# Second block's expert weights: every other chunk issued from ScalarE's queue instead of all from SyncE's

**Trace summary.** The page is one execution under the profiler, slowest core; times in us unless marked ns, Lnnn a source line. Parts: engine busy times, 40 slices in busy tenths (PEclk is TensorE's granted clock), DMA queues, the critical chain, the costliest instruction groups (busy, mean ns, idle before and its releaser), DMA issues. The chain is left out here.

```text
span 3562.6 us, 41085 instructions
## 1 busy us (share of the span) xinstructions
PE 3141.8 (88%) x16301; PEld 1980.5 (56%) x16301; DVE 1364.2 (38%) x2165; ACT 987.0 (28%) x2224; POOL 822.9 (23%) x574
## 2 busy tenths in 40 slices
PE   5999997878959999968899598887998997779998
PEld 3778885657723333326567233332776645658877
DVE  2128876774321111114664321112637743233311
ACT  3112225654131221223353211011343302432211
POOL 3333324660001101113101000000433102434432
PEclk8999999998979999989999799999999998899999
DMA  6444454433099999952302899998123133132231
GB/s 224 148 146 135 161 183 145 148 110 121 25 391 393 402 398 396 404 180 97 143 1 101 320 411 408 415 407 359 57 83 110 63 130 112 48 113 92 69 134 42
DMA packets 272074, 697.21 MB, mean 196 GB/s; under 512 B 16032, under 2 KB 62972, under 8 KB 269580
## 3 DMA queue, kind: packets, MB, share of 16 engines
q1 hardware_dynamic: 263104, 672.35, 50.0%
q0 software_dynamic: 6656, 16.78, 1.9%
q10 hardware_dynamic: 2124, 5.46, 0.4%
HBM read 647.30 MB, written 47.25 MB: 195 GB/s over the span
## 5 line engine op out<-in xcount | busy, mean ns | idle before, releaser
L608 PE MATMUL ps<-h_parts,weights_high 128*128 128x512 f32 (+3 forms) x2560 | 746.5, 377 | 29.2 <-PEq L258 17.4
L134 POOL TENSOR_TENSOR weights_low<-ring,weights_high 128x1024 fp32r<-128x1024 f32 (+1 forms) x205 | 499.4, 2439 | 713.1 <-ACT weights_high L127 703.0
L608 PEld LDWEIGHTS ps<-h_parts,weights_high 128*128 128x128 f32 (+2 forms) x2560 | 466.0, 190 | 140.6 <-POOL weights_low L134 26.4
L608 PE MATMUL ps<-h_parts,weights_low 128*128 128x512 f32 (+2 forms) x1280 | 479.8, 375 | 0.0
L1986 PE MATMUL ps<-area 128*32 128x512 f32 (+1 forms) x1632 | 286.6, 598 | 4.9 <-ACT area L2073 4.7
L608 PEld LDWEIGHTS ps<-h_parts,weights_low 128*128 128x128 f32 (+1 forms) x1280 | 242.4, 189 | 47.6 <-issue 0.8
L127 ACT ACTIVATE weights_high<-ring 128x1024 fp32r<-128x1024 f32 (+1 forms) x138 | 143.8, 1051 | 252.3 <-PE ps L608 233.2
L608 PE MATMUL ps<-weights_high,h_parts 128*128 128x512 f32 x608 | 198.1, 401 | 7.1 <-PEq L258 7.1
L2181 PE MATMUL ps<-area 128*64 128x512 f32 x816 | 182.5, 601 | 15.3 <-ACT area L2260 6.2
L1986 PEld LDWEIGHTS ps<-area 128*32 128x32 f32 (+1 forms) x1632 | 84.2, 124 | 191.9 <-issue 186.9
L1074 DVE SCALAR_TENSOR_TENSOR area<-area,param_columns 128x772 f32<-128x772 f32 x128 | 184.2, 1439 | 10.0 <-issue 0.4
(11 more groups left out here) (449 smaller groups left out, 4801.3 us busy)
## 6 DMA issues: line engine op xcount, KB each, us to landing
area<-in_moe_w SPq DMA_DIRECT2D x102, 2048.0 KB, 19.0
ring<-in_moe_w SPq DMA_DIRECT2D x54, 2048.0 KB, 19.3
weight_parts<-in_moe_w SPq DMA_DIRECT2D x36, 2048.0 KB, 21.1
ring<-in_ada_w SPq DMA_DIRECT2D x24, 2048.0 KB, 8.1
ring<-in_ssd_in_w SPq DMA_DIRECT2D x12, 2048.0 KB, 7.9
ring<-in_w_in SPq DMA_DIRECT2D x11, 2048.0 KB, 8.8
ring<-in_w_ffn_in SPq DMA_DIRECT2D x10, 2048.0 KB, 7.9
area<-x_dram SPq DMA_DIRECT2D x12, 1024.0 KB, 5.0
```

Of the source, the lines that this page charges most:

```text
L134: pool.tensor_tensor(lo, views[k][:, ks, cols], hi, ALU.subtract).then_inc(self.low_p, 1)
L608: mm = pe.matmul(out, a, b, start=start and n == 0, stop=stop and n == 2)
```

**Timings so far.**

| | us |
|---|---|
| median of three runs | 3567.05 (3565.38 to 3571.29) |
| the profiled execution | 3564.33 |
| its span, first to last instruction | 3562.6 |
| TensorE busy | 3141.8 |
| ScalarE busy | 987.0 |
| share of queue q1 in the time of the 16 DMA engines | 50.0% of the span |

**Computes.**

```python
def moe_ec(h, router_w, w1, w3, w2):
    b, T, _ = h.shape
    cap = EC_CAPACITY * T // N_EXPERTS
    logits = jnp.einsum('btd,de->bte', h, router_w, preferred_element_type=jnp.float32)
    aff = jax.nn.softmax(logits, axis=-1)
    gate, idx = lax.top_k(jnp.swapaxes(aff, 1, 2), cap)
    bidx = jnp.arange(b)[:, None, None]
    xg = h[bidx, idx]
    a = jnp.einsum('becd,edf->becf', xg, w1)
    g = jnp.einsum('becd,edf->becf', xg, w3)
    y = jnp.einsum('becf,efd->becd', jax.nn.silu(a) * g, w2)
    y = y * gate[..., None].astype(y.dtype)
    return jnp.zeros_like(h).at[bidx, idx].add(y.astype(h.dtype))
```

**Change tried.**

`Stream.load_to` is split: the body that issues one chunk becomes `Stream.load`, which takes the issuing engine. In `experts_combined` SP issues chunks 10, 12, 14, ... 94, and ScalarE issues 11, 13, 15, ... 95. ScalarE does that in each expert behind its `gathered_out(e + 1)`, and issues all odd chunks below 6e + 15 that it hasn't yet issued: 11 and 13 in expert 0; 6e + 9, 6e + 11 and 6e + 13 in experts 1 to 13; 93 and 95 in expert 14. By then the slots of these chunks have been released by TensorE's earlier products. The other uses of the stream, and the first block's experts, are left as they are.

```diff
+    def load(self, eng, n):
+        e, c = divmod(n, CHUNKS)
+        name, part = (("moe_w1", "moe_w3")[c % 2], c // 2) if c < 4 else ("moe_w2", c - 4)
+        src = self.ins[name][self.layer, e][part * HALF:(part + 1) * HALF, :].rearrange("(k p) n -> p k n", p=P)
+        if n >= len(self.slots):
+            eng.wait_ge(*self.released(n - len(self.slots)))
+        eng.dma_start(self.view(n), src).then_inc(self.landed[n % len(self.slots)], 16)
+
     def load_to(self, sp, end):
         for n in range(self.loaded, min(end, CHUNKS * E)):
...
+            self.load(sp, n)
             self.loaded = n + 1
...
+        queued = stream.loaded
         block = st.block()
...
-            stream.load_to(sp, CHUNKS * E)
+            for n in range(queued, CHUNKS * E, 2):
+                stream.load(sp, n)
...
             gathered_out(0)
+            n = queued + 1
             for e in range(E):
                 act.wait_ge(a_s, e + 1)
                 act.activation(h, ps[:, A, :], ACT.Silu).then_inc(sa_s, 1)
@@
                 act.activation(flat(hT), ps[:, G, :], ACT.Copy).then_inc(hT_s, 1)
                 if e + 1 < E:
                     gathered_out(e + 1)
+                while n < min(CHUNKS * e + 4 + len(stream.slots), CHUNKS * E):
+                    stream.load(act, n)
+                    n += 2
```

**Outcome.** New time over old: 1.0045, so close to no change.

The changed kernel takes 3584.08 us (median of five runs, 3577.77 to 3586.8) against 3567.23 for the kernel before (five runs): a ratio of 1.0045, with a 95% interval of 1.0033 to 1.0058. It is 16.9 us slower; 17 were forecast. The five runs of each kernel spread over 9 and 6 us, and by the interval the loss is 12 to 21 us. Lines behind the edited ones are numbered 5 to 9 higher (2181 is 2186, 2250 is 2255, 2258 is 2264, 2260 is 2266, 2292 is 2301), and all chunks are issued from line 206.

What follows compares the result with a forecast made beforehand. Weight transfers were taken to bound the expert stage; 17.2 us of order plus 1.7 of rest land chunk 85 18.9 later, the end 14.8 to 18.3 later; 17 taken, 3567 + 17 = 3584 us, range 3570 to 3597.

Steps and rivals of the forecast that it cites:

- Issue: Chunk issues on SP and ScalarE: ScalarE's cost covered before the next silu, halving SP's issues gains nothing; charged nothing.
- Sharing: Two full queues share the rate about evenly, sum unchanged: a chunk takes 5.2 us alone, 10.4 beside another.
- the rival of a higher rate: Two queues cover each other's gaps between transfers in the stage's 85 chunks; at 439 GB/s 3550 us; chance 0.09.
- Later issue: At the stage's start ScalarE issues odd chunks later than SP did; DMA engines rest 1.7 us more.
- Order: Evens move ahead of odds needed sooner; 3.3 chunks at 5.2 us, 17.2 us, before chunk 85.
- From chunk 85 to the end: Experts 14 and 15 after chunk 85 lands: 2.6 us slow products plus 53.3 of work, 55.9 us.
- Nothing moves: Rival: stage bound by bytes, same bytes and shared rate, so the end stays; 3567 to 3571 us, chance 0.15.
- The queue runs dry: Rival: ScalarE's queue empties in even experts, SP's evens take the whole rate; 30 us, 3597; chance 0.13.

Runs made afterwards that it cites:

- the two kernels with one queue: All chunks issued by SP, odd chunks behind evens wanted later: up to three evens ahead, 3578.53 us (1.0037 against the kernel before); one ahead, 3570.76 us (1.0011).
- the evens early: Changed kernel with roles exchanged: SP issues 10 and the odd chunks, ScalarE the evens from 12 close to slot release; 3568.94 us, 1.0013 against the kernel before.
- the repeat: The changed kernel run again unaltered, on the same chip as the evens early; 3583.13 us, 1.0053 against the kernel before.
- three evens ahead: All chunks from SP in the changed kernel's transfer order, odd chunks behind three evens from chunk 31; 3578.53 us, 1.0037 against the kernel before.

**Why the prediction was right.**

*Issue.* Costed at nothing, and right: SP no longer waited in its issues (0.37 us in the median), and the stage gained nothing. ScalarE's third issue took up to 8.9 us, more than the 4.8 that I had allowed, but silu still waited for TensorE in all 16 experts.

*Sharing.* Right: between 2050 and 2450 us q1 and q10 moved nearly the same, and all queues together 411 GB/s, where it was 412 with one queue for the chunks:

```profile
DMA packets 41551, 164.52 MB, mean 411 GB/s; under 512 B 1424, under 2 KB 1424, under 8 KB 41537
...
q1 hardware_dynamic: 20547, 81.61, 50.5%
q10 hardware_dynamic: 20030, 79.55, 49.3%
```

With that the rival of a higher rate is out.

*Later issue.* The rest of 1.7 us at the start was there: SP issued 12 and 14 at 2023.70 and 2030.56 and ScalarE's first issue came at 2032.14; from 2030 to 2032 the core moved 184 GB/s.

*Order.* The main term, 3.3 chunks and 17.2 us, was measured at 3.2. That the order is what costs is shown by the two kernels with one queue, and that a second queue adds at most a few microseconds by the one with the evens early. Chunk 85 landed 17.7 us later, where 18.9 were worked out; against the 0.1 of the kernel before it is 3.1 chunks, 16.1 us, and with the rest of 1.7 that closes.

*From chunk 85 to the end.* The size that was off. I charged 2.6 us of slow products behind the wait for 85; that wait was 1.75 us in this profile, and the two experts took 53.6 us instead of 55.9, against 56.5 before. So the stage grew by 14.8 and not by 17.7 us. The rule behind that charge, slow products behind a wait over 3 us, is not borne out. In the repeat the wait for 85 was as long as in the kernel before, and the products behind it took their usual time:

```profile
2435.75 3.65 PE L2186 MATMUL ps<-weight_parts,area 128*64 128x512 f32 x16 [3.44 <-DMA area<-in_moe_w]
```

The first profile of the change has slow products behind a wait of 1.96 us (32 in 8.78) and none behind 2.94. They went with the granted clock: behind the wait for 85 it was 0.50 in the kernel before (2416.50 to 2420.00), the lower level of 1.2 GHz, and 1.00 in the repeat (2435.75 to 2439.40), after idle times of 3.42 and 3.44 us. Which waits it follows stays open here.

I had placed the sum between 14.8 and 18.3 and taken 17. The mechanism is right, but that the medians differ by 16.9 is partly luck: the stage gives 14.8, the lower end, and the runs hold more than the stage. In the table the three ways of counting differ by 3 to 4 us for the change, and the repeat gives 18.6 between the medians.

*The rivals.* "Nothing moves" fails as argued against it: bytes and rate are the same, but the end hangs on chunk 85, and the DMA engines rest at 2460. "The queue runs dry" did not come about: ScalarE's queue moved just its 38 chunks beside SP's 40.2, and the lead stayed at three (2.95 chunks when 25 ended, 3.0 at 49).

**What to carry to other kernels.**

Where transfers are the bound, as here, a second queue gave no more bytes, but it changed their order: two full queues got half of the rate each (81.61 and 79.55 MB), and a chunk that isn't needed yet moved beside one that is waited for. Count the bytes that move before the last awaited chunk; each that could have come later is a delay at the pace of the stream. Look for the gain where the engines rest, as in the wait for the first free slot here.

**What was not expected of the hardware.**

ScalarE's issues did not wait for its running activations. The prediction placed them behind gathered_out, some 2.9 us later than they came. In expert 5 of the changed kernel, timeline of ACT:

```profile
2174.38 0.60 ACT L2266 ACTIVATE area<-ps 128x512 f32<-128x512 f32 x1 [4.70 <-issue]
2174.41 0.37 ACTq L206 DMA_DIRECT2D weight_parts<-in_moe_w  x1
2174.82 0.52 ACTq L206 DMA_DIRECT2D area<-in_moe_w  x1
2174.87 0.70 ACT L2255 ACTIVATE area<-ps,modulation_columns 128x64 f32<-128x64 f32 x2
2175.39 8.88 ACTq L206 DMA_DIRECT2D area<-in_moe_w  x1
2175.45 1.89 ACT L2255 ACTIVATE area<-ps,modulation_columns 128x64 f32<-128x64 f32 x6
```

The issues stand behind all these activations in the program, yet the first begins 0.03 us after the copy of line 2266 has begun, before the eight pieces of line 2255, and the third sits for 8.88 us while six pieces run. So an issue did not wait for the engine's earlier instructions here. It does hold up later ones. In the kernel with the evens early, an issue stands between silu and the copy of the hidden rows; in expert 5 it took 7.78 us, the copy began only when it was over, and TensorE, which waits for the copy, stood for 3.31 us instead of the usual 0.78:

```profile
2154.29 0.60 ACT L2264 ACTIVATE area<-ps 128x512 f32<-128x512 f32 x1 [15.33 <-PE ps L2186]
2154.30 7.78 ACTq L206 DMA_DIRECT2D area<-in_moe_w  x1
2162.12 0.60 ACT L2269 ACTIVATE area<-ps 128x512 f32<-128x512 f32 x1 [7.23 <-issue]
```
```profile
2162.86 8.78 PE L2186 MATMUL ps<-area 128*64 128x512 f32 x32 [3.31 <-ACT area L2269]
```

Over the stage such delays of TensorE come to 4.7 us there (17.2 us of waits for the copy, 12.5 in the change). They stand before later waits for chunks; how much of them reached the stage's end is not shown. In the change the issues stand where only the next silu comes behind them.

The pace of one and the same stream is not constant at full share: in the execution of the kernel with three evens ahead it stayed near 390 GB/s for some 40 us between two gathers, where the kernel before had 419 to 426 in most slices of the same stretch. What sets it is open. It may be part of why medians and stage lengths in the table part by up to 7 us: the stage is that of one execution, and in this kernel that execution took 9.2 us more than the median.
